# A streaming encoder layer: a new order table, the samples' output tile in column halves, banks freed by VectorE and one LRU multiply moved to GpSimd

## The chip, the cores and the metric

The kernel runs on the 8 cores of one Trainium2 chip. Each core takes one prompt stream and two sample streams; the cores don't speak to each other. The metric is the device time of the slowest core in microseconds. A core has TensorE (matmuls), VectorE, ScalarE, GpSimd and SyncE, each with its own queue of instructions, and 16 DMA engines. In the profile they are PE (PEld its weight loads, PEq and the like their sequencers), DVE, ACT, POOL and SP.

## What is computed

Per core: 2048 prompt rows and 64 sample rows (2 streams of 32) of width 2048.

```python
z = x @ W_in + b_in          # 4608 columns
q, k, v, g_attn, x_lru, g_lru = split(z, [1024, 1280, 1536, 2560, 3584])
# attention: 16 query heads, 4 key heads, 64-row blocks, each against its own and the two blocks before,
# ALiBi bias and a learned sink per head
# LRU, per channel:
xc = conv_b + sum(conv_in[:, j:j+T] * conv_w[j] for j in range(4))
r, i = sigmoid(blockdiag(xc, w_ga) + b_ga), sigmoid(blockdiag(xc, w_gx) + b_gx)
a = exp(-8 * r * softplus(-lambda))
h[t] = a[t] * h[t-1] + sqrt(1 - a[t]**2) * (i * xc)[t]
u = concat(attn * silu(g_attn), h * silu(g_lru))
y = LayerNorm(2**0.25 * x + u @ W_out) * ln_g + ln_b
```

Outputs are y for prompt and samples, the last 128 keys and values, the last three inputs of the convolution, and the last h.

## The kernel before

**Passes.** The prompt goes in two passes of 1024 columns; the 64 sample columns ride with pass 1 (1088 columns). Each pass has an input projection, with attention and LRU worked in between, and then an output projection.

**Input projection.** 34 blocks of 128 output columns (`x0` to `x7` LRU inputs, `g0` to `g7` LRU gates, `K0`, `K1`, `q0` to `q7`, `a0` to `a7` attention gates) and the values `V`. `BLOCKS` gives their order. A block is 16 matmuls per group of columns (512 and 512 in pass 0; 512, 256 and 320 in pass 1), L528, each with its own weights. The first four blocks of pass 0 run together, row by row, as the input lands (L511). Weights come through three slots (`wb`); the load of a block (L1150, on GpSimd's queue) waits until TensorE has done the block three before it. A group's result goes to one of four banks in turn, and ScalarE moves it out (`ev`).

**Order.** Between the halves of each group stand attention and LRU steps, by a table written out by hand, `HALVES`: one word for each half, one letter for each step. `S` is a unit's scores on TensorE (L617) with the bias and the maximum on VectorE (L986, L991), `E` the exponentials on ScalarE (L819), `N` the scaling on VectorE (L1015) and the transposing DMA to `PTs`, `V` the product with the values on TensorE (L645), `O` its move to `uT`; `l` is the next step of the LRU list. Every engine runs its own part of one common list, so the table fixes the order on each of them, and semaphores do the rest. Pass 0 has 32 attention units, pass 1 has 36.

**LRU.** Eight channels of 128, steps `STAGES`. The convolution's taps run on VectorE (L935, L918), the cast to `xcb` on ScalarE (L772), two gate products on TensorE (L585), tanh, exp, square and root on ScalarE (up to L803); then on VectorE stage 9 (L943, `ii = (ii + 1) * xc`), stage 11 (L948, `ii = ii * mm`, with the root in `mm`), stage 12 (the scan, L951) and stage 13 (times the gate into `uT`, L962). `lr_d` counts eight VectorE steps a channel (`NLD = 8`).

**Output projection.** Tiles of 128 rows, 8 in pass 0, 9 in pass 1; the ninth holds the 64 sample rows on 64 partitions. A tile is four column groups of 512 (banks 0 to 3 for even tiles, 4 to 7 for odd), 16 matmuls each (L655): rows 8 to 15 of `uT` (LRU) with `woB`, rows 0 to 7 (attention) with `woA`. The first two tiles first take all their `woB` rows, after every LRU channel is done, and then `woA`, whose four quarters are loaded over the LRU's and taps' buffers on GpSimd's queue (L1197), the first after stage 9 of the last channel. In pass 1 the transposes of the states (L665) come before this.

**Norm.** VectorE adds `alpha * x` to each bank with a row sum (L1127), then the negated mean (L1132, L1135). ScalarE squares (y - mean) (L851); its output goes back to the tile's four banks, and so they are free for TensorE only when it is through. Root (L854), reciprocal (L1140). The tail of tile t-1, two passes over 2048 columns (L1110, L1115), comes after the mean of tile t. SyncE's queue loads x (`xr_load`), and stores the rows (L1276); at the end of pass 0 much of pass 1 waits for the last of these stores, since the norm's buffers lie where attention's are.

## Time and profile before

| | |
|---|---|
| median of 3 runs | 948.3 us (946.71 to 950.36) |
| profiled execution | 944.74 us, span of its slowest core 943.6 us (the cores: 931.4 to 943.6) |
| mean granted TensorE clock, slowest core | 0.973 |
| TensorE busy | 841.1 us, 89% of the span |
| its weight loads | 423.1 us, 45% |
| VectorE busy | 591.9 us, 63% |
| ScalarE busy | 484.6 us, 51% |
| GpSimd busy | 88.3 us, 9%, all of it the issuing of DMAs |

The span falls into stretches: to 66 us the input lands; to 342 us pass 0's input projection with attention and LRU; to 462 us its output projection; to 800 us pass 1's input projection; to 929 us its output projection; to 943.6 us the end of the last tile. A busy share is a mean over these. What a change of one stretch is worth is read from what ends TensorE's idle time there, and after 929 us from the chain on VectorE and ScalarE.

### The profile page before, as it was taken

How to read it: one execution, taken by the hardware profiler on the slowest of the kernel's cores; microseconds unless marked ns; L12 is line 12 of the kernel's file. 1: busy time of each engine (PE TensorE's matmuls, PEld its weight loads, DVE VectorE, ACT ScalarE, POOL GpSimd, SP SyncE). 2: the span in 40 equal slices, each digit the busy share in tenths (PEclk: the TensorE clock that was granted, in tenths of full speed). 3: DMA queues.
4: the chain of work that ended last, by engine and by line, in shares of the span. 5: the costliest groups of instructions: out<-in, count | busy, mean ns of one | idle time of the engine just before them, and what ended most of it. 6: DMA issues, size and time to landing. Idle time of an engine off the chain costs nothing.

```text
span 943.6 us, 14949 instructions; the slowest of 8 cores (931.4 to 943.6 us)
## 1 busy us (share of the span) xinstructions
PE 841.1 (89%) x4660; PEld 423.1 (45%) x4744; DVE 591.9 (63%) x1216; ACT 484.6 (51%) x1090; POOL 88.3 (9%) x141
## 2 busy tenths in 40 slices
PE   5779999898899898999999997989989888999993
PEld 1235533333343343444556853545545545434441
DVE  0026477887778851754723478878898798155655
ACT  0055467868568640221244648696968876031221
POOL 9000011111000031000020000000000000000000
PEclk9999999999899998999999999999999989999997
DMA  9996079989675589998487346576755555964323
GB/s 129 155 189 101 1 113 129 129 122 143 99 115 81 79 131 216 259 217 223 171 179 122 45 65 107 81 107 108 101 91 78 92 79 91 220 258 155 149 80 111
DMA packets 126325, 120.75 MB, mean 128 GB/s; under 512 B 75036, under 2 KB 115356, under 8 KB 120424
## 3 DMA queue, kind: packets, MB, share of 16 engines
q0 software_dynamic: 47376, 60.33, 44.2%
q1 hardware_dynamic: 78872, 59.46, 24.4%
q8 instruction: 40, 0.66, 0.3%
q14 instruction: 37, 0.30, 0.1%
HBM read 144.53 MB, written 18.14 MB: 172 GB/s over the span
## 4 chain that ended last, share of the span: by engine, by line
PE 42%; DVE 24%; DMA 13%; issue 11%; ACT 7%; POOL 2%; DVEq 1%; ACTq 0%; SPq 0%; POOLq 0%
PE p_PS L655 22%; PE p_PS L528 15%; DMA s_wg<-wg 5%; DVE s_ssc L986 4%; DVE s_nmx L991 4%; DMA s_PTs<-s_P 4%; PE p_PS L541 3%; DVE s_P L1015 3%; DMA s_woA<-wouta 3%; ACT s_Pe L819 2%; DVE s_xc L918 2%; DVE s_mm L951 2%; DVE s_gA L873 1%; DMA yp<-s_yy 1%; DVE s_yy L1110 1%
## 5 line engine op out<-in xcount | busy, mean ns | idle before, releaser
L528 PE MATMUL p_PS<-s_xT,s_wb 128*128 128x512 bf16 (+2 forms) x2476 | 467.6, 343 | 9.2 <-issue 2.7
L528 PEld LDWEIGHTS p_PS<-s_xT,s_wb 128*128 128x128 bf16 x2528 | 241.6, 99 | 206.4 <-issue 31.1
L851 ACT ACTIVATE p_PS<-s_yy,s_lnst 128x2048 f32<-128x2048 f32 (+1 forms) x17 | 33.5, 1972 | 210.0 <-DVE s_lnst L1135 210.0
L655 PE MATMUL p_PS<-s_woA,s_uT 128*128 128x512 bf16 (+1 forms) x533 | 128.4, 385 | 4.5 <-DMA s_woA<-wouta 3.7
L655 PE MATMUL p_PS<-s_woB,s_uT 128*128 128x512 bf16 (+1 forms) x534 | 126.8, 383 | 4.2 <-ACT p_PS L851 2.7
L819 ACT ACTIVATE s_Pe<-s_ssc,s_negm 128x193 bf16<-128x193 f32 (+3 forms) x272 | 118.7, 445 | 18.8 <-DVE s_negm L993 11.5
L1127 DVE SCALAR_TENSOR_TENSOR s_yy<-s_yy,p_PS 128x512 f32<-128x512 f32 (+1 forms) x68 | 45.5, 683 | 116.4 <-PE p_PS L655 82.6
L1150 POOL DMA_DIRECT2D s_wb<-win x62 | 46.3, 758 | 635.1 <-PE p_PS L528 618.5
L655 PEld LDWEIGHTS p_PS<-s_woA,s_uT 128*128 128x128 bf16 (+1 forms) x544 | 54.3, 100 | 70.4 <-issue 9.1
L655 PEld LDWEIGHTS p_PS<-s_woB,s_uT 128*128 128x128 bf16 (+1 forms) x544 | 53.6, 99 | 68.8 <-issue 6.8
L865 DVE SCALAR_TENSOR_TENSOR s_gbuf<-s_tA,s_gbuf 128x512 f32<-128x512 f32 (+2 forms) x40 | 23.4, 594 | 76.5 <-ACT s_gbuf L764 76.4
L762 ACT ACTIVATE s_tA<-p_PS,s_bth 128x512 f32<-128x512 f32 (+2 forms) x80 | 48.6, 608 | 44.0 <-PE p_PS L528 29.0
L986 DVE TENSOR_TENSOR s_ssc<-p_PS,s_bias 128x768 f32<-128x768 f32 (+2 forms) x68 | 62.5, 920 | 11.3 <-PE p_PS L617 9.6
L991 DVE TENSOR_REDUCE s_nmx<-s_ssc 128x4 f32<-128x768 f32 (+2 forms) x68 | 62.7, 921 | 7.7 <-DVE s_ssc L986 0.9
L1015 DVE TENSOR_SCALAR s_P<-s_Pe,s_rinv 128x192 bf16<-128x192 bf16 (+3 forms) x272 | 55.0, 271 | 19.8 <-DMA s_PTs<-s_P 12.5
L918 DVE SCALAR_TENSOR_TENSOR s_xc<-s_xl,s_cst,s_xc 128x1024 f32<-128x1024 f32 (+1 forms) x48 | 63.3, 1320 | 3.6
L819 ACT ACTIVATION_READ_ACCUMULATOR s_Pe<-s_ssc,s_negm 128x1 f32 x272 | 52.3, 192 | 0.0
L755 ACT ACTIVATE s_xl<-p_PS,s_cst 128x512 f32<-128x512 f32 (+1 forms) x32 | 19.7, 625 | 58.1 <-PE p_PS L511 42.2
L511 PE MATMUL p_PS<-s_xT,s_w 128*128 128x512 bf16 x126 | 31.4, 391 | 18.3 <-DMA s_xT<-xt 18.2
L1115 DVE SCALAR_TENSOR_TENSOR s_yy<-s_yy,s_lnst,s_lnb 128x2048 f32<-128x2048 f32 (+2 forms) x19 | 40.2, 2125 | 3.1 <-DVE s_yy L1110 3.1
L745 ACT ACTIVATE s_QT<-p_PS,s_btq 128x512 bf16<-128x512 f32 (+2 forms) x40 | 23.9, 609 | 34.5 <-PE p_PS L528 34.5
L1110 DVE SCALAR_TENSOR_TENSOR s_yy<-s_yy,s_lnst,s_lng 128x2048 f32<-128x2048 f32 (+1 forms) x17 | 39.8, 2341 | 0.5 <-DMA s_lnb<-lnb 0.5
(126 smaller groups left out, 751.6 us busy)
## 6 DMA issues: line engine op xcount, KB each, us to landing
s_wb<-win POOLq DMA_DIRECT2D x62, 512.0 KB, 6.8
s_yy<-xp SPq DMA_DIRECT2D x16, 1024.0 KB, 10.1
yp<-s_yy SPq DMA_DIRECT2D x15, 1024.0 KB, 4.0
s_woA<-wouta POOLq DMA_DIRECT2D x8, 1024.0 KB, 15.4
s_xT<-xt POOLq DMA_DIRECT2D x16, 272.0 KB, 70.2
s_xT<-xt POOLq DMA_DIRECT2D x16, 256.0 KB, 18.5
s_woB<-woutb POOLq DMA_DIRECT2D x8, 512.0 KB, 9.7
s_w<-w POOLq DMA_DIRECT2D x16, 128.0 KB, 16.3
```

What stands on the lines that cost most here:

```text
L528: ins = e.matmul(PS[:, b, 0:hi - lo], lhsT=wpart(p, i, k), rhs=xT[:, k, lo:hi], start=(k == 0), stop=(k == 15))
L655: ins = e.matmul(PS[0:nr, b, :], lhsT=uT[:, k, t * 128:t * 128 + nr], rhs=rhs, start=(k == 8), stop=(k == 7))
L762: t_a.on(e.activation(out=tA[s % 2][:, 0:hi - lo], in_=src, func=AF.Tanh, bias=bih, scale=0.5))
L819: ins = e.activation(out=Pe[:, u % 2, w, 0:nk + 1], in_=ssc[:, u % 2, w, ko_:ko_ + nk + 1], func=AF.Exp, bias=negm[:, u % 2, w:w + 1], acc ...
L918: lr_d.on(e.scalar_tensor_tensor(out=xc[:, 0:w], in0=xl[:, i:i + w], scalar=cw[:, c, i:i + 1], in1=xc[:, 0:w], op0=ALU.mult, op1=ALU.add))
L986: k = sb_d.on(e.tensor_tensor(out=here.rearrange("p (h a) k -> p h a k", h=2), in0=PS[:, 3:5, 0:384].rearrange("p h (a k) -> p h a k", a=2 ...
L991: k = mx_d.on(e.tensor_reduce(out=nmx[:, u % 2, :], in_=here, axis=AX.X, op=ALU.max, negate=True))
L1015: ins = e.tensor_scalar(out=P[:, u % 2, w, at:at + nk], in0=Pe[:, u % 2, w, 0:nk], scalar1=rinv[:, u % 2, w:w + 1], scalar2=1.0, op0=ALU.m ...
L1110: n = tail_d.on(e.scalar_tensor_tensor(out=yy[0:nr, yb, :], in0=yy[0:nr, yb, :], scalar=lnst[0:nr, yb, 5:6], in1=lng[0:nr, :], op0=ALU.add ...
L1115: tail_d.on(e.scalar_tensor_tensor(out=yy[0:nr, yb, lo:hi], in0=yy[0:nr, yb, lo:hi], scalar=lnst[0:nr, yb, 7:8], in1=lnb[0:nr, lo:hi], op0 ...
L1127: n = yev_d.on(e.scalar_tensor_tensor(out=part, in0=part, scalar=ALPHA, in1=PS[0:nr, (t % 2) * 4 + cg, :], op0=ALU.mult, op1=ALU.add, accu ...
L1150: w_in_s[PL.slot[(p, i)]].on(e.dma_start(out=wtile(p, i), in_=win[i], max_dma_last_dim=WPACK), 16)
```

## The change

Four things. The names are those of the code above.

1. **Order.** `BLOCKS` and `HALVES` are new; steps and work are the same.
2. **LRU.** Stage 11 runs on GpSimd, in its queue among the weight loads; the scan waits for it with a semaphore of its own, `in_p`.
3. **Output stage.** The first two tiles take rows 8 to 14 after the seventh channel is done, and row 15 after the eighth. ScalarE's squares go to a buffer in SBUF (`junk`), and each bank is free when VectorE has moved it. The tail of tile t-1 comes after the first bank of tile t, with its reciprocal. The states are transposed ahead of tile 4 of pass 1, with an identity that is loaded beside the pair matrix.
4. **Samples' tile.** Columns 0 to 1023 of its 64 rows go to partitions 0 to 63 and columns 1024 to 2047 to partitions 64 to 127, in two banks in place of four. Everything on it is 1024 wide on 128 partitions. The two halves' row sums are added by TensorE: a matmul of one column with the `pair` matrix, once for the mean and once for the square. It has its own copy of the norm's weights, `lnp`.

```diff
-BLOCKS = ("x0 K0 g0 q0 q1 q2 x1 g1 V q3 x2 K1 q4 g2 x3 q5 g3 q7 x4 q6 g4 a4 x5 a6 a5 g5 x6 a7 a0 g6 x7 a3 a1 g7 a2"
+BLOCKS = ("x0 K0 g0 q0 q2 q1 x1 g1 V q3 x2 K1 q4 g2 x3 q5 g3 x4 q6 q7 a4 g4 x5 a5 g5 x6 a6 a7 g6 a0 x7 a3 a1 g7 a2"
...
-- ll l - l l ll - l ll - ll l l l - l - l lll - - l l - l - - S l SSE El lN NESl lS ENN lS VEV lOlN E S - Nl OllSVO
+l - - l ll lll - l l ll l l l l - l - - l ll - l - l - ll - S ES ES SNl - - ll El NS lNEl NES l lNE VNVSl O O ESlEVlO
...
-            nr, b = rows_of(p, t), (t % 2) * 4 + cg
+            b = (t % 2) * 4 + cg
...
-                free[b] = (ysq_a, 8 * p + t + 1)
+                free[b] = (yev_d, 4 * (8 * p + t) + cg + 1)
+
+        def y_samples():
+            for q in range(2):
+                bank_wait(q)
+                for k in list(range(8, 16)) + list(range(8)):
+                    for h in range(2):
+                        cg = 2 * h + q
+                        rhs = woA[:, cg, k, :] if k < 8 else woB[:, k - 8, cg * 512:(cg + 1) * 512]
+                        ins = e.matmul(PS[64 * h:64 * h + 64, q, :], lhsT=uT[:, k, NPP:NCOL], rhs=rhs, start=(k == 8),
+                                       stop=(k == 7))
+                y_mm.on(ins)
+            for q, (sem, val) in enumerate(((mu_d, 2 * 16 + 1), (ysq_a, 17))):
+                bank_wait(2 + q)
+                e.wait_ge(sem.sem, val)
+                pr_mm.on(e.matmul(PS[:, 2 + q, 0:1], lhsT=pair[:, 0:128], rhs=lnst[:, 0, 4 + 2 * q:5 + 2 * q], start=True,
+                                  stop=True))
...
-            e.wait_ge(lr_d.sem, NLD * 8 * (p + 1))
-            if p == 1:
-                states()
+            e.wait_ge(lr_d.sem, NLD * (8 * p + 7))
             e.wait_ge(woB_in.sem, 16 * 8)
             for t in range(2):
                 for cg in range(4):
                     bank_wait(4 * t + cg)
-                    y_part(p, t, cg, list(range(8, 16)))
+                    y_part(p, t, cg, list(range(8, 15)))
+            e.wait_ge(lr_d.sem, NLD * 8 * (p + 1))
+            for t in range(2):
+                for cg in range(4):
+                    y_part(p, t, cg, [15])
...
-                ysq_a.on(e.activation(out=PS[0:nr, b:b + 4, :].rearrange("p a b -> p (a b)"), in_=yy[0:nr, yb, :],
-                                      func=AF.Square, bias=lnst[0:nr, yb, 5:6], accum_out=lnst[0:nr, yb, 6:7]))
...
+                ysq_a.on(e.activation(out=junk[:, 0:w], in_=yy[:, yb, 0:w], func=AF.Square, bias=lnst[:, yb, 5:6],
+                                      accum_out=lnst[:, yb, 6:7]))
...
             elif stage == 11:
-                e.wait_ge(rt_a.sem, k + 1)
-                e.wait_ge(lr_d.sem, NLD * k + 5)
-                lr_d.on(e.tensor_tensor(out=ii[:, 0:w], in0=ii[:, 0:w], in1=mm[:, 0:w], op=ALU.mult))
+                return
             elif stage == 12:
-                e.wait_ge(lr_d.sem, NLD * k + 6)
+                e.wait_ge(in_p.sem, k + 1)
...
+                    if cg == 0 and t >= 1:
+                        tail(t - 1)
...
-                if t >= 1:
-                    tail(t - 1)
-                e.wait_ge(yrt_a.sem, k + 1)
-                n = rs_d.on(e.reciprocal(out=lnst[0:nr, yb, 7:8], in_=lnst[0:nr, yb, 7:8]))
...
+                if st[0] == "L" and st[2] == 11:
+                    k, w = 8 * p + st[1], CONVW[p]
+                    e.wait_ge(rt_a.sem, k + 1)
+                    e.wait_ge(lr_d.sem, NLD * k + 5)
+                    in_p.on(e.tensor_tensor(out=ii[:, 0:w], in0=ii[:, 0:w], in1=mm[:, 0:w], op=ALU.mult))
```

How the table and the moved multiply change the order, at three places. First VectorE in pass 0, around the last LRU channel, before:

```order
L943 SCALAR_TENSOR_TENSOR s_ii<-s_ii,s_xc 128x1024
L948 TENSOR_TENSOR s_ii<-s_ii,s_mm 128x1024
L951 SCALAR_TENSOR_TENSOR s_mm<-s_aa,s_hst,s_ii 128x1024
L865 SCALAR_TENSOR_TENSOR s_gbuf<-s_tA_83,s_gbuf 128x512
L1029 TENSOR_TENSOR s_uT<-p_PS,s_uT 128x4x64
L962 TENSOR_TENSOR s_uT<-s_mm,s_gbuf 128x1024
```

and now (L976 is stage 9, L982 the scan, L1031 and L1046 the scaling of probabilities, L1060 the move of a value bank, L993 stage 13):

```order
L976 SCALAR_TENSOR_TENSOR s_ii<-s_ii,s_xc 128x1024
L1031 RECIPROCAL s_rinv<-s_den 128x4
L1046 TENSOR_SCALAR s_P<-s_Pe,s_rinv 128x192 x4
L1060 TENSOR_TENSOR s_uT<-p_PS,s_uT 128x4x64
L982 SCALAR_TENSOR_TENSOR s_mm<-s_aa,s_hst,s_ii 128x1024
L1060 TENSOR_TENSOR s_uT<-p_PS,s_uT 128x4x64
L898 SCALAR_TENSOR_TENSOR s_gbuf<-s_tA_83,s_gbuf 128x512
L993 TENSOR_TENSOR s_uT<-s_mm,s_gbuf 128x1024
```

The multiply is gone from VectorE, and one unit's scaling and one value bank stand between stage 9 and the scan. On GpSimd's queue at the same place (end of pass 0) the multiplies, L1223, now stand among the loads of `wb` and ahead of `woA`:

```order
L1223 TENSOR_TENSOR s_ii<-s_ii,s_mm 128x1024
L1187 DMA s_wb<-win 128x4x512 x5
L1223 TENSOR_TENSOR s_ii<-s_ii,s_mm 128x1024
L1187 DMA s_wb<-win 128x4x512
L1223 TENSOR_TENSOR s_ii<-s_ii,s_mm 128x1024
L1239 DMA s_woA<-wouta 128x4096 x4
```

Before there were the loads alone, seven of `wb` and the four of `woA` in a row. Last, TensorE at the end of pass 1, before:

```order
L655 MATMUL p_PS<-s_woA,s_uT 128x512 x8
L655 MATMUL p_PS<-s_woB,s_uT 64x512 x8
L655 MATMUL p_PS<-s_woA,s_uT 64x512 x8
L655 MATMUL p_PS<-s_woB,s_uT 64x512 x8
L655 MATMUL p_PS<-s_woA,s_uT 64x512 x8
```

and now:

```order
L664 MATMUL p_PS<-s_woA,s_uT 128x512 x8
L676 MATMUL p_PS<-s_woB,s_uT 64x512 x16
L676 MATMUL p_PS<-s_woA,s_uT 64x512 x16
L676 MATMUL p_PS<-s_woB,s_uT 64x512 x16
L676 MATMUL p_PS<-s_woA,s_uT 64x512 x16
L682 MATMUL p_PS<-s_lnst,s_pair 128x1 x2
```

The samples' tile has as many matmuls as before (the four rows of 8 come twice before), in pairs for the two halves of the partitions, and the two sums follow.

## Rows read from the trace of the kernel before

**Rows 1.** Stretches: length, busy us and count of each engine, clock, DMA share, GB/s.

```profile
core 0: us, PE busy (x) PEld busy (x) DVE busy (x) ACT busy (x) POOL busy (x), PEclk, DMA share, GB/s
118.00:346.00 228.00, 203.23 (x1035) 84.70 (x1052) 182.14 (x377) 168.04 (x410) 23.90 (x33) 0.98 0.76 112
...
551.00:800.00 249.00, 222.97 (x1515) 127.53 (x1537) 209.62 (x493) 192.67 (x508) 17.94 (x26) 0.97 0.62 93
```

**Rows 2.** TensorE's groups, 118 to 346 us: busy, mean ns, idle before, releasers.

```profile
L645 PE MATMUL p_PS<-s_PTs,s_V 128*64 128x256 bf16 x120 | 12.6, 286 | 8.3 <-DMA s_PTs<-s_P 7.0 <-DVE s_uT L1029 0.9 <-DVE s_uT L1032 0.3
L617 PE MATMUL p_PS<-s_KT,s_QT 64*128 64x192 bf16 (+2 forms) x120 | 10.3, 251 | 9.1 <-DVE s_ssc L986 9.1
L585 PE MATMUL p_PS<-s_xcb,s_wg 128*128 128x512 bf16 x22 | 6.9, 379 | 5.7 <-ACT s_xcb L772 4.9 <-ACT s_aa L780 0.5
```

**Rows 3.** The same view of 551 to 802 us.

```profile
L645 PE MATMUL p_PS<-s_PTs,s_V 128*64 128x256 bf16 x128 | 13.4, 296 | 4.4 <-DVE s_uT L1029 2.8 <-DMA s_PTs<-s_P 1.4 <-ACT s_uT L828 0.2
L617 PE MATMUL p_PS<-s_KT,s_QT 64*128 64x192 bf16 x128 | 11.0, 250 | 5.9 <-DVE s_ssc L986 5.2 <-ACT s_QT L745 0.7
L585 PE MATMUL p_PS<-s_xcb,s_wg 128*128 128x512 bf16 x21 | 7.6, 403 | 11.0 <-ACT s_xcb L772 9.3 <-ACT s_aa L780 0.6 <-ACT s_gA L764 0.5
```

**Rows 4.** Multiply and scan (ns min/median/max), and the page's loads of wb.

```profile
L948 DVE TENSOR_TENSOR s_ii<-s_ii,s_mm x16: 1217/1253/1301, 78.5 to 789.6; 128x1024 f32<-128x1024 f32 x8, 128x1094 f32<-128x1094 f32 x8
...
L951 DVE TENSOR_TENSOR_SCAN s_mm<-s_aa,s_hst,s_ii x16: 2329/2350/2352, 79.8 to 792.4; 128x1024 f32<-128x1024 f32 x16
...
s_wb<-win POOLq DMA_DIRECT2D x62, 512.0 KB, 6.8
```

**Rows 5.** Start of pass 0's output: timeline (start, us, engine, idle before), one stretch.

```profile
337.19 0.54 POOL L1197 DMA_DIRECT2D s_woA<-wouta  x1 [23.98 <-DVE s_ii L943]
...
342.89 13.97 PE L655 MATMUL p_PS<-s_woB,s_uT 128*128 128x512 bf16 x63 [1.00 <-DVE s_hst L964]
...
370.94 1.86 PE L655 MATMUL p_PS<-s_woA,s_uT 128*128 128x512 bf16 x4 [3.71 <-DMA s_woA<-wouta]
...
346.00:371.00 25.00, 21.18 (x98) 9.44 (x99) 2.62 (x9) 0.00 (x0) 11.25 (x20) 0.98 1.00 195
```

**Rows 6.** Timeline: TensorE's wait before tile 2, pass 0 and pass 1.

```profile
378.17 1.89 PE L655 MATMUL p_PS<-s_woB,s_uT 128*128 128x512 bf16 x8 [0.71 <-ACT p_PS L851]
...
828.44 1.97 ACT L851 ACTIVATE p_PS<-s_yy,s_lnst 128x2048 f32<-128x2048 f32 x1 [27.15 <-DVE s_lnst L1135]
...
830.68 3.47 PE L655 MATMUL p_PS<-s_woB,s_uT 128*128 128x512 bf16 x8 [1.99 <-ACT p_PS L851]
```

**Rows 7.** Timeline: TensorE's wait for the gate weights in pass 1.

```profile
489.73 0.59 PE L585 MATMUL p_PS<-s_xcb,s_wg 128*128 128x512 bf16 x2 [1.21 <-DMA s_wg<-wg]
```

**Rows 8.** Timeline: first and last eight of the samples' tile's 64 matmuls.

```profile
915.34 1.91 PE L655 MATMUL p_PS<-s_woB,s_uT 128*64 128x512 bf16 x8
...
927.45 1.89 PE L655 MATMUL p_PS<-s_woA,s_uT 128*64 128x512 bf16 x8
```

**Rows 9.** Value matmuls: one alone (ns min/median/max); two and four in the timeline.

```profile
L645 PE MATMUL p_PS<-s_PTs,s_Vc x8: 297/297/297, 659.4 to 795.6; 128*64 128x256 bf16 x8
...
795.64 0.30 PE L645 MATMUL p_PS<-s_PTs,s_Vc 128*64 128x256 bf16 x2
...
326.75 0.41 PE L645 MATMUL p_PS<-s_PTs,s_V 128*64 128x256 bf16 x4
```

**Rows 10.** Timeline of the end; the last row is an f32 matmul (ns).

```profile
929.44 0.68 DVE L1127 SCALAR_TENSOR_TENSOR s_yy<-s_yy,p_PS 64x512 f32<-64x512 f32 x1 [2.76 <-PE p_PS L655]
...
930.56 2.33 DVE L1110 SCALAR_TENSOR_TENSOR s_yy<-s_yy,s_lnst,s_lng 128x2048 f32<-128x2048 f32 x1
930.78 1.97 ACT L851 ACTIVATE p_PS<-s_yy,s_lnst 64x2048 f32<-64x2048 f32 x1 [11.42 <-DVE s_lnst L1135]
...
935.42 2.33 DVE L1110 SCALAR_TENSOR_TENSOR s_yy<-s_yy,s_lnst,s_lng 64x2048 f32<-64x2048 f32 x1
937.92 2.47 DVE L1115 SCALAR_TENSOR_TENSOR s_yy<-s_yy,s_lnst,s_lnb 64x1024 f32<-64x1024 f32 x2 [0.17 <-DVE s_yy L1110]
...
L570 PE MATMUL p_PS<-s_identf,s_kf x2: 272/300/327, 569.7 to 570.0; 128*128 128x128 f32 x2
```

145 lines of the change are left out of this document (91 added, 54 removed).

## The prediction

> **What bounds the kernel now.** I read the stretches first, then TensorE's groups in each, then the timeline where two stages meet. TensorE has most of the work everywhere: in the two input projections with attention and LRU it is busy 203 of 228 us and 223 of 249 us, while VectorE is busy 182 and 210 us of the same stretches [rows 1]. In the output projections TensorE goes tile after tile and the others follow. So time is won in two ways only: take columns from TensorE or the path after its last matmul, or close TensorE's gaps. The gaps in the first pass's stretch (24.8 us) end mostly with the scores' banks that VectorE empties late (9.1), a turned tile of probabilities that lands late (7.0 of 8.3) and xcb, which needs VectorE's taps (4.9) [rows 2]; in the second pass xcb (9.3), the scores' banks (5.2) and VectorE's emptying of the value banks (2.8) lead [rows 3]. Some 33 us of gaps hang on VectorE, directly or through ScalarE. The profiled execution took 944.74 us for a span of 943.6; the median of the runs is 948.3, 3.6 us above it. I work out a difference on the profiled one and take it off the median.
>
> **The multiply on GpSimd.** Sixteen VectorE multiplies of 1.22 to 1.30 us, 20.0 us in all (16 x 1.253), leave VectorE [rows 4]. The trace has no arithmetic on GpSimd. The nearest row below is the same multiply on VectorE, 1.24 us; the nearest above is the slowest VectorE pass over the same 1024 columns, the scan, 2.35 us [rows 4]. I take 2.35, since GpSimd may well be the slower engine and nothing in the rows says that it isn't. The Trainium skill (GPSIMD Engine Reference, Performance versus the Vector engine) gives 4497 ns for a 2048-column f32 tensor_tensor; an estimate from it is 2.25 us for 1024 columns and 2.4 for 1094, and the sum by it would be the same. No row here shows it.
>
> What it moves: the scan now waits for GpSimd, and the root, the multiply and the scan still follow one another, so a channel's chain is 1.1 us longer (2.35 - 1.24) wherever nothing stands between them. In the last channel of pass 0 the new order puts a scaling of probabilities and one emptied value bank between them, about 1.4 us of other VectorE work; in the sixth channel of pass 1 nothing. What is queued behind a waiting scan is the biasing of scores and the emptying of value banks, for which TensorE waits. On GpSimd the weight loads now stand behind the multiply in one queue; each is issued two blocks of the projection ahead of its use (32 matmuls or 6.9 us apiece, without the attention between them) and lands in 6.8 us in the median [rows 4], so some 7 us of delay stay hidden, except where the DMA engines are full.
>
> **The new order table.** It can't be priced from rows. What it can give has bounds: at best VectorE's 20.0 us come back in full; at worst every multiply's longer way is on the path, 16 x 1.1 = 17.6 us lost. TensorE has 89% of both stretches already and VectorE 80% and 84%, so neither is the bound alone. Of the 33 us of gaps behind VectorE, the relief (20.0 of 392 us of VectorE's work, 5%) should close perhaps 8; the longer chain on the path at a few of the sixteen channels gives back about 4. **Input projections: 4.0 us won**, bounds -20 and +17.6.
>
> **Start of the output projections.** TensorE may start seven of eight LRU rows before the last channel is done. In pass 1 it didn't wait there; the gain is nothing. In pass 0 it waited 1.0 us, but soon after it stands 3.71 us for the fourth quarter of woA, which lands 33.7 us after the first was issued at 337.19 and the DMA engines' share is 1.00 from 346 on [rows 5]. That first load now stands behind GpSimd's last multiply: **1.1 us lost**, and the 1.0 us is swallowed by the same wait.
>
> **Banks freed by VectorE, not by ScalarE's squares.** In pass 1 TensorE has finished tiles 0 and 1 and stands 1.99 us until the square of tile 0 is through. After that stop it goes on at half its pace: the next eight matmuls take 3.47 us, where eight take 1.89 elsewhere [rows 8], which costs 1.6 more [rows 6]. Bank 0 was emptied long before, so both go: **3.6 us**. In pass 0 the same wait is 0.71 us; the slow stretch there follows the woA wait and stays: **0.7 us**. New is that VectorE finishes tile t-1 after the first bank of tile t, some 5 us before it empties the other three. TensorE needs those banks again only after the whole next tile, 13.8 us later, so this is hidden; at tile 1 of pass 0, where the norm's weights land late, VectorE is later still by that wait, and has two tiles in which to catch up.
>
> **Change of pass.** The last tiles of pass 0 are written some 4.9 us earlier, since the tail of tile 6 (as tile 7's of pass 1, 930.56 to 935.42 [rows 10]) no longer follows the last bank. What waits for these stores is the load of the gate weights, for which TensorE stood 1.21 us at 489.73 [rows 7]: **1.2 us**.
>
> **The samples' tile.** Before, 64 matmuls of 64 rows run from 915.34 to 929.34, 8 in 1.89 us or 0.216 apiece [rows 8]. After, each pair writes the two column halves. The value matmuls already do this: one alone takes 297 ns and two take 0.30 us, four 0.41 us [rows 9]; in turn the second would have started 0.11 us later. So pairs run side by side and the tile takes 6.9 us instead of 13.8.
>
> The path to the end, with T the tile's start (915.33): the first bank is full at T+3.6 and emptied at T+4.4; then comes the tail of tile 7, 4.9 us (2.33, 2.35, the reciprocal and their gaps), to T+9.35. The second bank, full at T+7.1, has waited. From its emptying to the row sum 1.2 us; to TensorE and back 0.8 (an f32 matmul of 0.27 to 0.33 us, its weights and two semaphores; bounds 0.5 and 1.5); the mean 0.15; the square over 1024 columns 1.3 with its accumulator (1.97 and 0.19 at 2048); TensorE again 0.8; root and reciprocal 0.8; two last passes of 512 columns 1.3 (2.47 for two of 1024); from there to the end 3.2 as before, and 0.7 for two more DMAs issued. Together 10.25, the end at T+19.6. Before it was T+28.3 (943.6 - 915.33) [rows 10]. **8.7 us.** The states' transposes move from the start of pass 1's output to its fifth tile: they cost 1 us at either place. The pair matrix and a second copy of the norm's weights ride on SyncE's queue behind loads that are needed sooner.
>
> **Sum.** 4.0 - 1.1 + 3.6 + 0.7 + 1.2 + 8.7 = 17.1 us; 948.3 - 17.1 = **931.2 us**.
>
> **Rivals.** (1) The column halves don't overlap at 512 columns. For it: every row of overlap has 256. The tile takes 13.8, but then tile 7's tail is hidden: the end is T+24.3, 4.7 us later than forecast, 935.9.
> (2) VectorE is the real bound and its 20.0 us come back whole: 948.3 - 13.1 - 20.0 = 915.2. For it the gaps that end with VectorE [rows 2, 3]; against it TensorE's 89%, above VectorE's 80 and 84% [rows 1].
> (3) Slower: GpSimd and VectorE get in each other's way. Each multiply then holds up VectorE's passes for its whole 2.35 us: 37.6 us added for 20.0 removed, a net 17.6, and the longer chain delays the scan, the next channel's gate and its bank. If all of it is on the path, 948.3 - 13.1 + 17.6 = 952.8, slower than before. It decides once in-projection loses more than 13.1 us, three quarters of this. For it, VectorE is already 80 and 84% busy there, so a delay has little room [rows 1]. The Trainium skill (GPSIMD Engine Reference, Key points) says that GpSimd shares its SBUF interfaces with VectorE and contends with instructions that have two SBUF inputs; taps, scans and gates are such. No row shows how much that costs.
> (4) The change doesn't do what it says in the projections: the new order brings other gaps, a weight load late behind a waiting multiply, some 8 us lost where I have 4 won: 943.
>
> **Chances.** Forecast, 924 to 937: 0.55. Rival 1: 0.10. Rival 2: 0.12. Rival 3, from 940 to 955: 0.13. Rival 4: 0.10. The range from 916 to 946 leaves out the better end of rival 2 and the worse half of rival 3. A measurement of this kernel can tell about 0.5% from no change, 943.6 to 953.0 us: faster 0.82 (the forecast, rivals 1 and 2, half of 4), same 0.12, slower 0.06.
>
> **What would show it.** The samples' tile as 64 matmuls in 7 us, and 12 to 13 us from the last of them to the end. No gap of 2 us and no half-clock run after tile 1 of pass 1's output. A wait of about 5 us for woA in pass 0. GpSimd's multiply near 2.35 us, VectorE's scans waiting for it at a few channels and its taps and scans not longer than before. The two in-projection stretches shorter by some 2 us each; if they are longer by 6 each, rivals 3 or 4 hold and the forecast is wrong.

## The result, and the profile after

| | before | after |
|---|---|---|
| median of 20 runs each, on one chip | 946.95 us | 944.02 us |
| ratio, with its 95% interval | | 0.9965 (0.9948 to 0.9981) |
| mean span of the eight cores, profiled execution | 937.9 us | 933.1 us |

The change gains some 3 us where 17.1 were forecast: 0.35%, inside the 0.5% that the forecast took for no change, and inside its range from 916 to 946. The forecast's direction holds and its size doesn't. (A few executions in which the cores of a die ran at a clearly lower clock are left out of every ratio here, before and after alike.)

A single core of this program can be several us ahead of another, so I compare stages by the mean of the eight cores, each from the first TensorE row of one stage to that of the next in its timeline:

| stage (mean of 8 cores, us) | before | after |
|---|---|---|
| start, and input projections of pass 0 | 338.1 | 346.3 |
| output projections of pass 0 | 116.0 | 115.2 |
| input projections of pass 1 | 341.6 | 338.6 |
| output projections of pass 1, to the end | 142.1 | 133.1 |

The end gave 9.0 us. The first input projections took 8.2 back. These are single executions; the same stage in two more executions of the changed kernel took 348.1 and 347.9 us.

**The end is what the forecast drew.** TensorE's rows around the samples' tile and what follows, in the timeline of the kernel after (start, us, engine, line, what it writes and reads, idle before and its releaser; to be laid beside [rows 8, 10]):

```profile
922.27 1.92 PE L676 MATMUL p_PS<-s_woB,s_uT 128*64 128x512 bf16 x16
...
926.72 2.33 DVE L1142 SCALAR_TENSOR_TENSOR s_yy<-s_yy,s_lnst,s_lng 128x2048 f32<-128x2048 f32 x1
...
927.48 1.89 PE L676 MATMUL p_PS<-s_woA,s_uT 128*64 128x512 bf16 x16
929.23 2.35 DVE L1147 SCALAR_TENSOR_TENSOR s_yy<-s_yy,s_lnst,s_lnb 128x2048 f32<-128x2048 f32 x1 [0.18 <-DVE s_yy L1142]
931.50 0.68 DVE L1158 SCALAR_TENSOR_TENSOR s_yy<-s_yy,p_PS 128x512 f32<-128x512 f32 x1
...
932.59 0.35 PE L682 MATMUL p_PS<-s_lnst,s_pair 128*128 128x1 f32 x2 [3.22 <-DVE s_lnst L1165]
...
934.75 0.56 PE L682 MATMUL p_PS<-s_lnst,s_pair 128*128 128x1 f32 x2 [1.80 <-ACT s_junk L881]
935.40 0.26 ACT L887 ACTIVATE s_lnst<-p_PS,s_epsb 128x1 f32<-128x1 f32 x1 [0.80 <-PE p_PS L682]
...
935.87 1.28 DVE L1142 SCALAR_TENSOR_TENSOR s_yy<-s_yy,s_lnst,s_lnp 128x1024 f32<-128x1024 f32 x1
937.32 1.41 DVE L1147 SCALAR_TENSOR_TENSOR s_yy<-s_yy,s_lnst,s_lnp 128x512 f32<-128x512 f32 x2 [0.17 <-DVE s_yy L1142]
```

Sixteen matmuls now take what eight took, so the tile runs from 922.27 to 929.37, 7.1 us. The tail of tile 7 (926.72) is in the way, and the emptying of the second bank starts at 931.50, T+9.2 with T the tile's start. The end is at 942.8, T+20.5; on the other cores it is T+20.5 to T+20.8, and before it was T+28.3 or T+28.4 on all.

**The stop before tile 2 is gone.** TensorE in the timeline of the kernel after, pass 1, beside [rows 6]:

```profile
834.98 3.61 PE L664 MATMUL p_PS<-s_woA,s_uT 128*128 128x512 bf16 x16 [0.83 <-DMA s_woA<-wouta]
838.43 1.89 PE L664 MATMUL p_PS<-s_woB,s_uT 128*128 128x512 bf16 x8
840.15 1.89 PE L664 MATMUL p_PS<-s_woA,s_uT 128*128 128x512 bf16 x8
```

Tile 2 starts at 838.43 on the heels of tile 1, with no idle before it.

**The input projections of pass 0 are longer, and slower while they run.** The same stretches as [rows 1], moved to where they lie now:

```profile
core 7: us, PE busy (x) PEld busy (x) DVE busy (x) ACT busy (x) POOL busy (x), PEclk, DMA share, GB/s
118.00:353.00 235.00, 207.72 (x1028) 84.27 (x1025) 178.09 (x363) 165.12 (x398) 37.28 (x37) 0.93 0.75 105
561.00:809.00 248.00, 227.09 (x1534) 127.94 (x1533) 203.86 (x488) 193.19 (x508) 33.07 (x31) 0.97 0.64 93
```

In the first, 235 us instead of 228. TensorE's gaps are 27.3 us (24.8 before), and its busy time is 4.5 us more for the same work, at a granted clock of 0.93 where it was 0.98. The mean of the eight cores, from 118 us to the first output matmul, says the same: 8.2 us longer, of which 4.1 are idle and 4.0 are busy time at a granted clock of 0.95 (0.99 before). What brought the clock down isn't shown. It isn't the sum of the gaps alone: in the run below in which GpSimd only waits, the clock was 0.96 with 17.8 us of gaps, fewer than the 20.5 before. VectorE's busy time is less by only 4.0 us, though the multiplies of the six channels in it, 6 x 1.25 = 7.5 us, left it.

**What the groups say of VectorE and GpSimd.** Line, engine, shapes, count, busy us and mean ns of one, idle before and its releasers. First two groups of the kernel before, then three of the kernel after:

```profile
L948 DVE TENSOR_TENSOR s_ii<-s_ii,s_mm 128x1024 f32<-128x1024 f32 (+1 forms) x16 | 20.2, 1260 | 16.5 <-ACT s_mm L803 16.1
...
L1015 DVE TENSOR_SCALAR s_P<-s_Pe,s_rinv 128x192 bf16<-128x192 bf16 (+3 forms) x272 | 55.0, 271 | 19.8 <-DMA s_PTs<-s_P 12.5
```

```profile
L1046 DVE TENSOR_SCALAR s_P<-s_Pe,s_rinv 128x192 bf16<-128x192 bf16 (+3 forms) x272 | 61.3, 293 | 30.3 <-DMA s_PTs<-s_P 23.8 <-DVE s_rinv L1031 0.3
...
L982 DVE TENSOR_TENSOR_SCAN s_mm<-s_aa,s_hst,s_ii 128x1024 f32<-128x1024 f32 x16 | 37.5, 2346 | 43.2 <-POOL s_ii L1223 43.2
...
L1223 POOL TENSOR_TENSOR s_ii<-s_ii,s_mm 128x1024 f32<-128x1024 f32 (+1 forms) x16 | 38.8, 2427 | 141.9 <-ACT s_mm L834 71.8 <-DVE s_ii L976 70.1
```

The multiply takes 2.43 us on GpSimd (forecast 2.35). Two things catch the eye. VectorE stands 43.2 us for it at the scan, with everything queued behind; before, it stood 16.1 us at the multiply for the root. And the scaling of probabilities, L1046, takes 61.3 us where it took 55.0: its longest is 2360 ns, where it was 539. This stretch of the timeline shows why:

```profile
240.78 2.34 POOL L1223 TENSOR_TENSOR s_ii<-s_ii,s_mm 128x1024 f32<-128x1024 f32 x1 [7.86 <-DVE s_ii L976]
240.83 3.06 DVE L1046 TENSOR_SCALAR s_P<-s_Pe,s_rinv 128x128 bf16<-128x128 bf16 x4
```

Four scalings of 128 bf16 columns usually take some 0.7 us. Here they start 0.05 us behind GpSimd's multiply and take 3.06: one of them has stood for the multiply's whole length, 2.3 us. The Trainium skill (SBUF — State Buffer, Who interferes with whom) says that whichever of VectorE in a 2-port mode and GpSimd issues first has the shared port pair for its whole instruction, and that the other is fully blocked. By that rule, the trace agrees: 2.3 us of hold for 2.34 of multiply. Three of the 272 scalings are held so on every core, all three in pass 0, and on two cores one more in pass 1.

The forecast's two fears, the hold and the longer chain, are thus both in the trace. The experiments had to say which of them costs what, and whether the forecast's gain was there beside them.

### The profile page after: what moved, and what is told of

Its sections match the earlier page's. It is cut to its first block, busy times and chain, and to the rows that moved or that the text cites. A ratio compares the mean times of both kernels' runs of the same rounds, so it can differ in the third digit from the quotient of the medians.

```text
span 942.8 us, 15049 instructions; the slowest of 8 cores (921.7 to 942.8 us)
## 1 busy us (share of the span) xinstructions
PE 846.1 (90%) x4748; PEld 421.5 (45%) x4748; DVE 579.3 (61%) x1198; ACT 484.0 (51%) x1090; POOL 127.7 (14%) x157
## 4 chain that ended last, share of the span: by engine, by line
PE 40%; DMA 19%; DVE 18%; issue 10%; ACT 7%; POOL 4%; DVEq 1%; ACTq 0%; POOLq 0%; SPq 0%
PE p_PS L664 18%; PE p_PS L537 16%; DMA s_PTs<-s_P 7%; DMA s_wg<-wg 6%; DMA s_woA<-wouta 5%; DVE s_ssc L1017 3%; DVE s_nmx L1022 3%; DVE s_P L1046 3%; PE p_PS L550 2%; DVE s_xc L951 2%; POOL s_ii L1223 2%; ACT s_Pe L850 2%; DVE s_mm L982 1%; DMA yp<-s_yy 1%; DVE s_gA L906 1%
## 5 line engine op out<-in xcount | busy, mean ns | idle before, releaser
L537 PE MATMUL p_PS<-s_xT,s_wb 128*128 128x512 bf16 (+2 forms) x2528 | 482.7, 348 | 2.4 <-DMA s_wb<-win 1.3
L881 ACT ACTIVATE s_junk<-s_yy,s_lnst 128x2048 bf16<-128x2048 f32 (+1 forms) x17 | 33.2, 1952 | 200.5 <-DVE s_lnst L1173 200.5
L850 ACT ACTIVATE s_Pe<-s_ssc,s_negm 128x193 bf16<-128x193 f32 (+3 forms) x272 | 118.8, 446 | 32.9 <-DVE s_P L1046 17.8
L664 PE MATMUL p_PS<-s_woA,s_uT 128*128 128x512 bf16 x512 | 119.1, 379 | 5.4 <-DMA s_woA<-wouta 5.4
L664 PE MATMUL p_PS<-s_woB,s_uT 128*128 128x512 bf16 x512 | 118.7, 379 | 0.0
L1158 DVE SCALAR_TENSOR_TENSOR s_yy<-s_yy,p_PS 128x512 f32<-128x512 f32 x66 | 43.3, 683 | 84.9 <-DMA s_yy<-xp 53.8
L1046 DVE TENSOR_SCALAR s_P<-s_Pe,s_rinv 128x192 bf16<-128x192 bf16 (+3 forms) x272 | 61.3, 293 | 30.3 <-DMA s_PTs<-s_P 23.8
L664 PEld LDWEIGHTS p_PS<-s_woA,s_uT 128*128 128x128 bf16 x512 | 49.9, 98 | 66.5 <-issue 6.8
L664 PEld LDWEIGHTS p_PS<-s_woB,s_uT 128*128 128x128 bf16 x512 | 50.0, 98 | 60.0 <-issue 0.4
L793 ACT ACTIVATE s_tA<-p_PS,s_bth 128x512 f32<-128x512 f32 (+2 forms) x80 | 48.9, 611 | 43.7 <-PE p_PS L537 27.3
L898 DVE SCALAR_TENSOR_TENSOR s_gbuf<-s_tA,s_gbuf 128x512 f32<-128x512 f32 (+2 forms) x40 | 24.8, 630 | 67.8 <-ACT s_gbuf L795 67.7
L982 DVE TENSOR_TENSOR_SCAN s_mm<-s_aa,s_hst,s_ii 128x1024 f32<-128x1024 f32 x16 | 37.5, 2346 | 43.2 <-POOL s_ii L1223 43.2
L1223 POOL TENSOR_TENSOR s_ii<-s_ii,s_mm 128x1024 f32<-128x1024 f32 (+1 forms) x16 | 38.8, 2427 | 141.9 <-ACT s_mm L834 71.8
L520 PE MATMUL p_PS<-s_xT,s_w 128*128 128x512 bf16 x128 | 32.4, 404 | 17.8 <-DMA s_xT<-xt 17.7
## 6 DMA issues: line engine op xcount, KB each, us to landing
s_yy<-xp SPq DMA_DIRECT2D x16, 1024.0 KB, 11.4
```

What stands on the lines that cost most here:

```text
L537: ins = e.matmul(PS[:, b, 0:hi - lo], lhsT=wpart(p, i, k), rhs=xT[:, k, lo:hi], start=(k == 0), stop=(k == 15))
L664: ins = e.matmul(PS[:, b, :], lhsT=uT[:, k, t * 128:t * 128 + 128], rhs=rhs, start=(k == 8), stop=(k == 7))
L793: t_a.on(e.activation(out=tA[s % 2][:, 0:hi - lo], in_=src, func=AF.Tanh, bias=bih, scale=0.5))
L850: ins = e.activation(out=Pe[:, u % 2, w, 0:nk + 1], in_=ssc[:, u % 2, w, ko_:ko_ + nk + 1], func=AF.Exp, bias=negm[:, u % 2, w:w + 1], acc ...
L982: ins = e.tensor_tensor_scan(out=mm[:, 0:NPP], data0=aa[:, 0:NPP], data1=ii[:, 0:NPP], initial=hst[:, c:c + 1], op0=ALU.mult, op1=ALU.add)
L1046: ins = e.tensor_scalar(out=P[:, u % 2, w, at:at + nk], in0=Pe[:, u % 2, w, 0:nk], scalar1=rinv[:, u % 2, w:w + 1], scalar2=1.0, op0=ALU.m ...
```

## The experiments

Theory A: GpSimd's multiply holds VectorE up (my rival 3), and this is most of the price. Theory B: the price is the longer way of each channel from root to scan. Beside both stands the question of what VectorE's 20 us are worth.

### Parts of the change alone

The new output stage alone: the old table, the multiply on VectorE.

```diff
             elif stage == 11:
-                return
+                e.wait_ge(rt_a.sem, k + 1)
+                e.wait_ge(lr_d.sem, NLD * k + 5)
+                lr_d.on(e.tensor_tensor(out=ii[:, 0:w], in0=ii[:, 0:w], in1=mm[:, 0:w], op=ALU.mult))
             elif stage == 12:
-                e.wait_ge(in_p.sem, k + 1)
+                e.wait_ge(lr_d.sem, NLD * k + 6)
```

> The new output stage alone: order table and VectorE multiply as before, the rest as in the changed kernel. Theory A (the output stage gives what the sum said, 13 to 14 us, and the input projections lose it again): 933 us against 947. Rival B (the output stage itself gives little, since its gains are given back at its edges): 941 to 945 us, as the changed kernel.

Measured: 933.8 us, 0.985 (0.9816 to 0.9884).

The same edit with the new table kept:

> The changed kernel with the LRU's multiply back on VectorE, in the same place of the order. Theory G (GpSimd's multiply holds up VectorE's fast or two-input instructions for its whole 2.4 us, and lengthens the channel): faster than the changed kernel by 5 to 12 us, 932 to 939, and no scaling of probabilities over 0.6 us. Theory T (the new order table is what loses, the place of the multiply matters little): within 3 us of the changed kernel, 941 to 947. If VectorE's 20 us of relief matter more than the holding up, it is slower, 950.

Measured: 926.8 us, 0.9786 (0.9748 to 0.9823). The same kernel was measured three times more: 0.9843 (0.975 to 0.9935) later on the same chip, 0.981 (0.9767 to 0.9853) and 0.9838 (0.979 to 0.9886) on two others.

The old table with the multiply on GpSimd:

> The changed kernel with the order table of before; the multiply stays on GpSimd. Theory G: slower than the output stage alone by 5 to 15 us, 940 to 948, with long scalings of probabilities wherever they fall on a multiply. Theory T: as fast as the output stage alone within 3 us, about 933.

Measured: 941.5 us, 0.9928 (0.9901 to 0.9955).

The changed kernel beside these three:

> The changed kernel again, on the chip of the three others, so that they can be compared with it. 944 us, 0.3% under the kernel before, by both theories.

Measured: 945.0 us, 0.9974 (0.9948 to 1.0).

All four stand against the same runs of before (948.6 us). The output stage is worth 1.5%, 14.2 us of the forecast's 948.3, with an interval from 11 to 17; without the 1.1 us that GpSimd's multiply was to cost there, its terms summed to 3.6 + 0.7 + 1.2 + 8.7 = 14.2. That the two agree to the tenth is luck: the terms one by one don't (they come below), and by the mean of the eight cores over the same executions the gain is 12.4 us. With VectorE's multiply the new table gives a further 7.0 us (9.8 by the mean of the cores). GpSimd's multiply costs 7.8 us with the old table and 18.2 with the new one (8.2 and 17.8 by the mean of the cores). So the new table is 7 us better than the old with the one; with the other it is 3.5 worse on the slowest core and level in the mean of the cores (934.2 and 934.4 us). The error is the multiply's. Where TensorE's groups feel it, in the kernel with the new table and VectorE's multiply:

```profile
L594 PE MATMUL p_PS<-s_xcb,s_wg 128*128 128x512 bf16 x64 | 20.5, 405 | 14.8 <-DMA s_wg<-wg 7.4 <-ACT s_xcb L803 5.4 <-ACT s_gA L795 1.4
```

and in the changed kernel (columns as above):

```profile
L594 PE MATMUL p_PS<-s_xcb,s_wg 128*128 128x512 bf16 x64 | 20.5, 408 | 21.2 <-ACT s_xcb L803 11.8 <-DMA s_wg<-wg 7.8 <-ACT s_gA L795 0.8
```

TensorE waits for xcb, which is the next channel's taps, and these stand behind the late scan: 11.8 us against 5.4. In the mean of the eight cores it is 13.6 against 6.2, and 13.9 in the kernel before: what the new table won here, the multiply took back.

The stages (mean of 8 cores, us) show a second place, the output projections of pass 0:

| | start and input 0 | output 0 | input 1 | output 1 |
|---|---|---|---|---|
| old table, VectorE | 338.1 | 115.7 | 339.2 | 132.8 |
| new table, VectorE | 338.0 | 111.9 | 333.4 | 133.2 |
| old table, GpSimd | 341.9 | 115.8 | 343.5 | 134.2 |
| new table, GpSimd | 348.1 | 116.5 | 337.7 | 133.0 |

With the new table and VectorE's multiply TensorE waits 0.1 us for woA in pass 0, in the mean of the cores, and 4.2 us with GpSimd's. The reason stands in the timelines, of the first on its slowest core:

```profile
333.14 0.57 POOL L1236 DMA_DIRECT2D s_woA<-wouta  x1 [23.16 <-DVE s_ii L976]
...
344.52 15.43 PE L664 MATMUL p_PS<-s_woB,s_uT 128*128 128x512 bf16 x64
```

and of the kernel after, where the output starts at 353.09:

```profile
346.24 2.34 POOL L1223 TENSOR_TENSOR s_ii<-s_ii,s_mm 128x1024 f32<-128x1024 f32 x1 [24.58 <-ACT s_mm L834]
348.54 0.60 POOL L1239 DMA_DIRECT2D s_woA<-wouta  x1
```

The first load of woA is issued 11.4 us ahead of the output there and 4.6 us ahead here, since it stands behind a multiply that first waits for the root.

### A multiply on GpSimd that nobody's scan waits for

```diff
+                    e.wait_ge(rt_a.sem, k + 1)
+                    e.wait_ge(lr_d.sem, NLD * k + 5)
+                    in_p.on(e.tensor_tensor(out=xc[:, 0:w], in0=xc[:, 0:w], in1=aa[:, 0:w], op=ALU.mult))
```

> The changed kernel with the gated input's multiply back on VectorE (926.8 us), and with a second, superfluous multiply of the same width put on GpSimd for each channel (xc by aa, both dead by then), at the place in GpSimd's queue and behind the same waits that the real one has in the changed kernel. The scan doesn't wait for it; only the next channel's first tap and the first woA load do. VectorE so has 20 us more work than in the changed kernel. Theory A, GpSimd's multiply holds VectorE's scalings of probabilities up while it runs: they again show a longest of 2.3 us or more, and the time is 5 to 10 us above 926.8, 932 to 937. Theory B, the longer chain of a channel (root, multiply on GpSimd, scan) is what costs the 18 us: there is no such chain here, and the time stays within 2 us of 926.8. If both have a share, the excess over 926.8 is A's share of the 18.2 us.

Measured: 956.6 us, 1.0058 (1.0034 to 1.0081): not 5 to 10 us above the base (0.9786) but 2.7%, some 26. Its groups show a thing that neither theory had:

```profile
L985 DVE TENSOR_TENSOR_SCAN s_mm<-s_aa,s_hst,s_ii 128x1024 f32<-128x1024 f32 x16 | 53.4, 3338 | 1.1
L1049 DVE TENSOR_SCALAR s_P<-s_Pe,s_rinv 128x192 bf16<-128x192 bf16 (+3 forms) x272 | 59.6, 290 | 26.0 <-DMA s_PTs<-s_P 19.6
...
L1229 POOL TENSOR_TENSOR s_xc<-s_xc,s_aa 128x1024 f32<-128x1024 f32 (+1 forms) x16 | 50.0, 3123 | 142.5 <-ACT s_mm L834 71.3 <-DVE s_ii L977 71.2
```

The two run into each other: the scan goes from 2348 ns to 3338, and GpSimd's multiply from 2427 to 3123. In the changed kernel they can't meet, since the scan waits for the multiply. The run shows that holding VectorE up is dear (32 us more of VectorE's busy time, 26 us of time, though the longer scans lengthen the channels' chain too), yet it doesn't price the changed kernel, where VectorE's busy time holds 10 us of it (579.3, less the 569.3 that are left of 589.5 without its multiplies). The Trainium skill (SBUF — State Buffer, Who interferes with whom) says that a VectorE instruction with two SBUF inputs contends with a GpSimd instruction that reads SBUF. By that rule, the trace agrees: a scan of two f32 inputs is longer by 1.0 us.

### GpSimd's queue alone

```diff
+                    e.wait_ge(rt_a.sem, k + 1)
+                    e.wait_ge(lr_d.sem, NLD * k + 5)
+                    in_p.on(e.memset(dum[:, 0:1], 0.0))
```

> As the run before this one, but in place of the superfluous multiply GpSimd only sets one column of a scratch buffer, behind the same waits (the root and stage 9 of the channel). GpSimd's queue, with the weight loads behind it, is delayed as in the changed kernel but by the 2.35 us. If the weight loads that stand behind a waiting multiply are what costs (rival 4's late loads), this is 5 us or more above 926.8. By theories A and B both it is within 1.5 us of 926.8.

Measured: 931.6 us, 0.9786 (0.9745 to 0.9826), inside the 0.9786 to 0.9843 of the kernel without these waits, though on another chip than any of those. Waiting costs nothing that shows in the whole, so late loads aren't the main price. They aren't free either: TensorE's wait for woA in pass 0 is 3.0 us in the mean of the cores, where it was 0.1 to 0.2 in three traces of the kernel without the waits, and the output projections of pass 0 take 113.9 us instead of 111.3 to 111.9. Of rival 4's late loads those of wb fall and those of woA stand, at some 2 us.

### The multiply in pieces

```diff
-                    in_p.on(e.tensor_tensor(out=ii[:, 0:w], in0=ii[:, 0:w], in1=mm[:, 0:w], op=ALU.mult))
+                    for lo in range(0, w, 256):
+                        hi = min(lo + 256, w)
+                        ins = e.tensor_tensor(out=ii[:, lo:hi], in0=ii[:, lo:hi], in1=mm[:, lo:hi], op=ALU.mult)
+                    in_p.on(ins)
```

> The changed kernel (945 us) with GpSimd's multiply written as pieces of 256 columns, 4 for a channel of the first pass and 5 of the second. Theory A with a hold that ends with each GpSimd instruction: a piece takes some 0.6 us, the scaling's longest falls from 2.3 us to about 1.3, its mean comes back to 271 to 280 ns, and the time falls by up to half of A's share, to 937 to 942. Theory B: the chain is as long as before or longer by the pieces' own start, so 945 to 948. If VectorE's instruction is held across all pieces, the longest stays at 2.3 us and the time too.

Measured: 950.5 us, 0.9999 (0.9973 to 1.0026), some 3 us worse than the changed kernel's 0.9965 and 0.9974. The intervals touch; the mean of the eight cores, which scatters less, puts it at 5.5 us. The scaling (ns min/median/max in the first row) and the scan:

```profile
L1046 DVE TENSOR_SCALAR s_P<-s_Pe,s_rinv x272: 180/265/771, 123.9 to 797.4; 128x192 bf16<-128x192 bf16 x120, 128x160 bf16<-128x160 bf16 x8, 128x64 bf16<-128x64 bf16 x4, 128x128 bf16<-128x128 bf16 x4
...
L982 DVE TENSOR_TENSOR_SCAN s_mm<-s_aa,s_hst,s_ii 128x1024 f32<-128x1024 f32 x16 | 37.6, 2350 | 50.5 <-POOL s_ii L1225 50.5
```

The hold ends with each GpSimd instruction: the longest scaling is 771 ns instead of 2360. But the mean stays at 293 ns (eleven scalings of pass 0 are held instead of three, each for less), GpSimd's pieces take 47.4 us together instead of 38.8, and the scan waits 50.5 us instead of 43.2. The chain is longer (at its shortest 3.03 us from root to scan instead of 2.60) and the time follows the chain. The first sign for theory B.

### Who frees the banks

```diff
-                free[b] = (yev_d, 4 * (8 * p + t) + cg + 1)
+                free[b] = (ysq_a, 8 * p + t + 1)
```

> The changed kernel with the multiply back on VectorE (926.8 us), and with the banks of the output projections given free by ScalarE's squares, as in the kernel before, instead of by VectorE's emptying. By my sum that costs 3.6 us in the second pass (TensorE stands 2 us before tile 2 and then runs at half its pace for 1.6) and 0.7 in the first: 931.1. The rival: the stop and the half pace were a matter of where the tile stood, or the squares (now into an SBUF scratch) come earlier; then it stays at 926 to 928.

Measured: 938.3 us, 0.9868 (0.9818 to 0.9918), 6.7 us above the run beside it that differs only in this and the idle GpSimd step (931.6), and 4.9 above it by the mean of the cores. The idle step costs that run some 2 us through woA, so the edit's own share is larger by as much. TensorE in its timeline, once in pass 0 and once in pass 1:

```profile
392.17 3.41 PE L664 MATMUL p_PS<-s_woB,s_uT 128*128 128x512 bf16 x8 [3.62 <-ACT s_junk L881]
...
832.83 1.89 PE L664 MATMUL p_PS<-s_woB,s_uT 128*128 128x512 bf16 x8 [1.99 <-ACT s_junk L881]
834.55 1.89 PE L664 MATMUL p_PS<-s_woA,s_uT 128*128 128x512 bf16 x8
```

The stop of 1.99 us comes back in pass 1. In pass 0 a stop of 1.93 us comes back before tile 2 on every core, and on six of the eight a second follows, of 2.02 to 3.82 us. The kernel before had no second one, so this run overstates what the edit gained over it. The half pace behind the stop in pass 1 doesn't come back on this core, though it does on three others of the eight; in the kernel before it stood on four (2.68 to 3.47 us for eight matmuls) and was absent on the other four, at the same stop of 1.99.

### The halves of the samples' tile

```diff
-                for k in list(range(8, 16)) + list(range(8)):
-                    for h in range(2):
+                for h in range(2):
+                    for k in list(range(8, 16)) + list(range(8)):
```

> The changed kernel with the multiply on VectorE (ratio 0.979), and the samples' tile written as first all 16 matmuls of one column half, then the 16 of the other, in each bank, so that halves which stand next to each other in TensorE's queue no longer belong to different columns of the array (but at one place in each bank). If pairs overlap because they use different column halves, the tile goes from 7.1 to 13.8 us; the tail of tile 7 is then hidden behind it, and the end comes 4.7 us later by the sum of rival 1: ratio 0.984. If the tile stays at 7.1 us, it isn't the halves that make it short.

Measured: 0.989 (0.9822 to 0.9959) on a chip where the kernel with interleaved halves stood at 0.9843. Its timeline:

```profile
903.90 1.91 PE L676 MATMUL p_PS<-s_woB,s_uT 128*64 128x512 bf16 x8
...
906.73 0.38 PE L676 MATMUL p_PS<-s_woA,s_uT 128*64 128x512 bf16 x1
906.76 0.38 PE L676 MATMUL p_PS<-s_woB,s_uT 128*64 128x512 bf16 x1
...
913.51 1.89 PE L676 MATMUL p_PS<-s_woA,s_uT 128*64 128x512 bf16 x8
```

At the start and at the end of the tile eight matmuls again take 1.9 us instead of sixteen, so it is the alternation of column halves that makes the tile short. The tile takes 11.5 us and not 13.8: where one half gives way to the other, rows of the two show side by side. The end is at T+23.0 to T+23.4 on the eight cores, 2.6 us later than interleaved, where rival 1 would have had 4.7. The ratios themselves are too wide to tell 2.6 us; the trace does.

### The chain without the multiply

In these runs the gated input isn't multiplied by its root on either engine. GpSimd waits for the root and for stage 9, does something trivial, and the scan waits for that.

```diff
-                    in_p.on(e.tensor_tensor(out=ii[:, 0:w], in0=ii[:, 0:w], in1=mm[:, 0:w], op=ALU.mult))
+                    in_p.on(e.memset(dum[:, 0:1], 0.0))
```

A first set (its kernel before: 958.2 us) had intervals too wide for what was asked. The base, then one scratch column, then 24:

> The changed kernel with the gated input's multiply back on VectorE, once more, as the base of the three runs that follow on this chip. Earlier it stood at 0.9786 of the kernel before; it should again stand within 0.3% of that.

> The changed kernel with the multiply left out of both engines (so the gated input isn't multiplied by its root): at its place GpSimd sets one column of a scratch buffer and signals, and the scan waits for that. Against the run before this one it shows what VectorE's 20.2 us are worth with no price on the other side: at the forecast's 8 us of 20, a ratio of 0.970; if VectorE's time counts nearly in full, 0.960. If it is 0.975 or more, the relief was worth little, and the changed kernel had nothing to win there.

```diff
+                    for i in range(24):
+                        ins = e.memset(dum[:, i:i + 1], 0.0)
+                    in_p.on(ins)
```

> As the run before this one (multiply left out), but GpSimd sets 24 scratch columns one after the other before it signals, some 2.4 us by the 101 ns that one took: a chain as long as with GpSimd's multiply, without the multiply. The changed kernel stands at 0.997. Theory A (the multiply holds VectorE's instructions up, and that is most of the price): this run stays within 0.008 of the run before it, some 0.97, and the rest of the way to 0.997 is the hold. Theory B (the longer chain): it goes most of the way, to 0.985 or more. The scaling's longest should be back near 0.55 us in either case; if it isn't, single columns hold it too and the run doesn't tell the two apart.

Measured: 0.9843 (0.975 to 0.9935), 0.9783 (0.9704 to 0.9863) and 0.9787 (0.9713 to 0.9861). By its ratio the third speaks for theory A, but the run isn't what I meant it to be: the 24 columns took 0.86 us, not 2.4, and they held the scaling (longest 932 ns). Inconclusive.

A second set, on another chip (before: 947.5 us), with a delay that touches no SBUF:

```diff
+                    for i in range(32):
+                        e.wait_ge(rt_a.sem, k + 1)
                     in_p.on(e.memset(dum[:, 0:1], 0.0))
```

> Multiply left out of both engines, GpSimd sets one scratch column at its place, the scan waits for that; once more, beside the three other runs of this call. Earlier 0.978 with an interval of 0.8% to each side, 0.6% below the kernel with VectorE's multiply. It should again lie 5 to 10 us below that one.

> As the run before this one (multiply left out), with 32 more waits on the root's signal, long given by then, ahead of the scratch column: GpSimd passes time without touching SBUF. I expect some 30 to 70 ns a wait, so 1 to 2.2 us more for each channel's chain; the trace will say how much. The scaling's longest must stay near 0.55 us. Theory A (holding is most of the price): within 4 us of the run before it. Theory B (the longer chain is on the path at nearly every channel): the delay shows 16-fold, 16 to 35 us above the run before it, in proportion to what the trace gives. In between: the share is read off.

> The changed kernel once more, so that all four stand beside each other on one chip: 0.996 of the kernel before. What it has over the delay by waits is the hold and the rest of the 2.35 us.

> The changed kernel with the multiply back on VectorE, once more: 0.979 of the kernel before, some 17 us below the changed one.

And last, with 16 waits instead of 32, on another chip beside its base:

> As the delay by waits (multiply left out of both engines), with 16 waits instead of 32: some 1.1 us between the root and the scan's release, about what VectorE's own multiply took there (1.26). Against the kernel with VectorE's multiply beside it this has the same chain and 20.2 us less of VectorE's work, so the difference is the worth of the relief alone. If relief is worth the forecast's 8 us: a ratio near 0.971. If the price of the chain is a straight line through the two runs before (18.4 us for 2.25), this stands 9 us above the one with no delay, near 0.982, level with VectorE's multiply, and the relief is worth about nothing.

> The changed kernel with the multiply on VectorE, as the base of the run before this one on the same chip: 0.979 to 0.981.

Measured, with the shortest time in each trace from "root and stage 9 both done" to the scan's start, over the 16 channels:

| kernel | multiply | to the scan | ratio | us |
|---|---|---|---|---|
| one column | none | 0.33 us | 0.9727 (0.9694 to 0.9761) | 921.8 |
| 16 waits | none | 1.29 us | 0.9831 (0.9809 to 0.9853) | 933.8 |
| 32 waits | none | 2.26 us | 0.9916 (0.9885 to 0.9947) | 940.2 |
| changed | GpSimd | 2.60 us | 0.9974 (0.9949 to 1.0) | 946.0 |
| new table, base of the first, third and fourth row | VectorE | 1.43 us | 0.981 (0.9767 to 0.9853) | 929.3 |
| the same, base of the second row | VectorE | | 0.9838 (0.979 to 0.9886) | 939.1 |

The second and the last row come from a chip on which the kernel before took 951.1 us; between rows only the ratios are to be compared.

The scaling, the scan and TensorE's wait for xcb with 32 waits:

```profile
L1047 DVE TENSOR_SCALAR s_P<-s_Pe,s_rinv x272: 182/265/507, 120.7 to 792.7; 128x192 bf16<-128x192 bf16 x120, 128x160 bf16<-128x160 bf16 x8, 128x64 bf16<-128x64 bf16 x4, 128x128 bf16<-128x128 bf16 x4
...
L983 DVE TENSOR_TENSOR_SCAN s_mm<-s_aa,s_hst,s_ii 128x1024 f32<-128x1024 f32 x16 | 37.6, 2349 | 43.3 <-POOL s_dum L1226 43.3
...
L595 PE MATMUL p_PS<-s_xcb,s_wg 128*128 128x512 bf16 x64 | 21.4, 419 | 18.8 <-ACT s_xcb L804 12.3 <-DMA s_wg<-wg 4.7 <-ACT s_gA L796 1.4
```

No scaling is held (longest 507 ns). VectorE stands at the scan as long as in the changed kernel (43.3 against 43.2 us), and TensorE nearly as long for xcb (11.6 against 13.6 us in the mean of the cores; 6.2 without a delay). This is nearly the changed kernel without its hold, and it is 18.4 us slower than the one without a delay, on the slowest core and in the mean of the cores alike. What follows:

- **The chain.** Delays of 0.96 and 1.93 us per channel cost 1.04% and 1.89%: some 10 and 18 us for 15.4 and 30.9 us of delay. It is nearly a straight line, 0.6 us of time for each us. The slope rests on the two runs of one chip, and their intervals leave it between 0.44 and 0.72; the middle point comes from another chip. It holds everything that the delay moves, the later woA loads too (TensorE's wait for them in pass 0 is 2.3 us without a delay and 4.1 with 32 waits).
- **The hold.** From 32 waits to the changed kernel it is 5.7 us, 3.8 to either side by the intervals, and 3.4 by the mean of the cores. The changed kernel's chain is 0.34 us longer still, worth 0.6 x 16 x 0.34 = 3.3 by that line. So by the whole time the hold costs some 6 us or less, and its own share can't be told from 0. The traces say where it lies. In the changed kernel three of the 128 scalings of pass 0 are held on every core, and one of pass 1 on two of the eight; the scalings of pass 0 take 41.4 us together, 34.5 with 32 waits. The first input projections take 347.9 us against 341.4, while the other three stages together are 2.1 us shorter. So the hold is worth some 6 us in that stage, by one profiled execution of each.
- **The relief.** With 16 waits VectorE has 20.2 us less to do than in the base beside it, at a chain that is, if anything, shorter. The ratios are 0.9831 and 0.9838. One more thing differs, woA's late loads: the wait is 3.7 us against 0.2, and the output projections of pass 0 take 116.0 us against 111.9. Without that the relief may have been worth up to some 4 us; the input projections of both passes took 674.6 us, the base's 678.7, and 671.3 and 671.4 in two other executions of the base's kernel. So it is between nothing and some 4 us for 20.2 us of VectorE's work, and the forecast's 8 isn't there.
- **Late loads.** A GpSimd step that waits for the root, ahead of woA in its queue, costs some 2 us in the output projections of pass 0 before any delay is added (113.2 us with the single column, 111.3 with VectorE's multiply on the same chip).

Theory B holds for most of the price; the hold (theory A) and the late woA loads are smaller parts.

## Why the prediction was wrong, step by step

The step that failed is "**Input projections: 4.0 us won**": about 8 us of gaps closed by relieving VectorE, less about 4 for a longer chain at a few of the channels. The stages show 5.2 us lost in the two input projections (8.2 lost, 3.0 won, of which 1.2 may be the gate weights), and with them 9 of the missing 14 us; the comparison of runs puts the loss at 11.2 us, woA's late loads included. All three parts of the term were off:

- *The relief.* I let 5% less of VectorE's work close a quarter of the 33 us of gaps that end with it. But a gap that ends with VectorE isn't one that VectorE's total work makes. The scan's path was late, and the 20 us went into waiting: 16.1 us before, for the root at the multiply, 43.2 after, for GpSimd at the scan. The runs show the relief's worth as between nothing and some 4 us, where I had 8.
- *The chain.* I had it on the path "at a few of the sixteen channels", 4 us. The runs with delays show 0.6 us of time for each us of delay over all sixteen. Against VectorE's multiply the changed kernel's chain is 1.17 us longer (2.60 - 1.43), 18.7 us in all, so some 11 us.
- *The hold.* I had it as a rival at 0.13 with a condition of 13.1 us lost. It exists, on three bf16 scalings of pass 0 for 2.3 us each (the longest takes 2360 ns), and costs some 6 us of time or less. Rival 3 named the right two mechanisms but gave the hold 37.6 us and hung the chain on it as an extra; it was the other way round. "Taps and scans not longer than before", my sign against it, was true and didn't clear it, since the scalings were the ones held.

Beside them stood the one gain that I had not priced at all: the new table by itself, 7 us with VectorE's multiply. 7 won, 11 lost by the chain, up to 6 by the hold and some 2 by woA's loads make 6 to 12 lost; run against run it is 18.2 for GpSimd less 7.0 for the table, 11.2 lost. And 14.2 won at the output less 11.2 is the 3 us of the result. I had written that the table can't be priced from rows, and then let one term stand for table, relief and chain together.

Point by point, the rest:

- *GpSimd's multiply at 2.35 us*: 2.34 to 2.50, mean 2.43. Right.
- *Loads behind it hidden*: right for wb. Not for woA: the forecast allowed 1.1 us for it against the kernel before, and there it fits (TensorE's wait for woA in pass 0 is 3.4 us against 1.7 in the mean of the cores). But with the multiply on VectorE the new table takes this wait away (0.1 us), and that gain, some 4 us, was lost to GpSimd without being in the sum.
- *Pass 0's woA*: "a wait of about 5 us". There are two on this core, 1.42 and 3.15 us, together 4.6:

```profile
375.40 3.61 PE L664 MATMUL p_PS<-s_woA,s_uT 128*128 128x512 bf16 x16 [1.42 <-DMA s_woA<-wouta]
382.17 3.61 PE L664 MATMUL p_PS<-s_woA,s_uT 128*128 128x512 bf16 x16 [3.15 <-DMA s_woA<-wouta]
```

- *Banks freed by VectorE, 3.6 + 0.7 us*: right in kind. Both sizes came from one core. In pass 1 the stop of 1.99 us stands on all eight, the half pace on only four. In pass 0 the stop was 0.71 us on core 0 and mostly 1.93 on the others. Undoing this edit alone costs 6.7 us, 4.9 by the mean of the cores, where the sum had 4.3; but the stages put 3.1 us of it into pass 0 (5 beside the kernel without the idle GpSimd step; 0.7 forecast) and 1.4 into pass 1 (3.6 forecast), so that the sum is near is partly luck.
- *The samples' tile and the end, 8.7 us*: 28.3 - 20.6 = 7.7. The tile took 7.1 (6.9), the emptying of the second bank starts at T+9.2 (9.35). The missing us is a pass that the path left out: ahead of the two passes of 512 columns VectorE makes one of 1024 (935.87, 1.28 us and a gap of 0.17). The two trips through TensorE took 0.6 and 0.8 us, where 0.8 each were forecast.
- *Rival 1* falls, and the run with the halves in turn shows that alternation is what counts; without it the end comes 2.6 us later, not 4.7, since some matmuls still overlap. *Rival 2* falls: VectorE wasn't the bound. *Rival 4* in part: the new order by itself was a gain, but it did fit badly with its new multiply (3.5 us worse on the slowest core than the old order with it, level in the mean), in part through the late loads of woA. The measured 944.0 lies 1 us from rival 4's 943 and inside rival 3's 940 to 955. Both are luck: neither had the chain as the main price.

Why the new table suffers more from GpSimd's multiply (18.2 us) than the old (7.8) can be placed. By the stages above GpSimd's multiply costs 4.6 us in pass 0's output with the new table and 0.1 with the old, where woA was late in any case (a wait of 3.7 us with VectorE's multiply, 3.3 with GpSimd's); 10.1 against 3.8 us in the first input projections; and 4.3 us in pass 1's with either. In the first input projections it is the hold that differs: three scalings stand behind a multiply with the new table, 6.9 us of VectorE's time, and with the old one hardly any (34.4 us for all of pass 0's scalings, as with 32 waits). That the stage is longer by 6.3 us more fits this, but no run moves the scalings alone.

The best of the complete kernels is the changed one with the multiply back on VectorE: 0.979 to 0.984 of before in four measurements, against 0.9965 and 0.9974 with it on GpSimd.

## What to carry to other kernels

Before moving a step to an idle engine, ask whether the step is on a chain. Time it from "inputs ready" to "next step starts", not by the load of the engine that it leaves: here 20 us of VectorE's work were worth 4 at most, and 1.2 us more on the way from root to scan, sixteen times, cost some 11 by the slope. Ask also which of the other engines' steps it will run beside: three scalings that met the multiply cost up to 6. If the price is in doubt, it can be had without building the step: leave it out and delay the signal by waits that are long given, then read the slope, and look at what else stands behind the delay in that queue (here the loads of woA). And an order table that is redone together with a moved step should be run with the step in its old place as well; the two effects had opposite signs here and hid each other.

## What the runs showed that I had not expected

- A GpSimd instruction holds a bf16 scaling of VectorE for as long as it lasts: 2360 ns beside a multiply of 2.34 us, 771 beside pieces of 256 columns (684 ns in the mean), 932 beside 24 single-column writes of 0.86 us in a row. Where GpSimd does neither, the longest is 609 ns on any core.
- A scan and a GpSimd multiply that meet lengthen each other, 2348 to 3338 ns and 2427 to 3123 ns in the mean.
- The same stop of 1.99 us on TensorE is followed by a stretch at about half pace on some cores and not on others. In the stretch of pass 1 on core 0 before, the granted clock was 0.52, next to the lower level of 1.2 GHz, and 1.00, the upper, in the rows on both sides:

```profile
826.00:828.40 2.40, 2.40 (x13) 1.01 (x11) 1.01 (x4) 0.00 (x0) 0.00 (x0) 1.00 0.99 393
830.70:834.10 3.40, 3.40 (x9) 1.29 (x10) 1.73 (x6) 1.49 (x2) 0.00 (x0) 0.52 1.00 419
834.20:838.00 3.80, 3.75 (x18) 1.68 (x18) 3.48 (x7) 2.18 (x3) 0.00 (x0) 1.00 0.33 136
```

- A wait whose signal has long been given takes GpSimd some 60 ns (1.93 us for 32).
